# A hybrid recurrent layer on eight cores: the 256-token sample tile placed among the state-only tiles, with activations of its own, other ring slots, four buffers for the output weights, and the last down projection block by block

## The chip, the cores and the metric
The program runs on all 8 cores of one Trainium2 chip. Each core works on its own inputs; the cores don't exchange data. The metric is the device time in microseconds of the slowest core; lower is better.

## The reference
One layer over prompt frames (4 x 4096 x 1024) and frames of running streams (32 x 64 x 1024), float32 in and out:

```python
h = rms_norm(x, norm1_g)
g_b, g_c, x_a, x_l, g_l = split(h @ w_in)            # 1024 -> 5 x 512
out_a = g_b * conv3_causal(g_c * x_a)
out_b = rg_lru(conv4_causal(x_l) + b) * gelu(g_l)     # h_t = a_t*h_{t-1} + b_t
x = x + concat([out_a, out_b]) @ w_out                # 1024 -> 1024
x = x + square(relu(rms_norm(x, norm2_g) @ w_up)) @ w_down   # 1024 -> 4096 -> 1024
y = rms_norm(x, norm_f_g)
```

The new conv buffers and recurrent states are outputs too.

## The kernel before, in words
**Tiles.** Two cores share a prompt stream of 4096 frames, 2048 each. Because the second half needs the recurrent state of the first, every core runs four state-only tiles L0 to L3 of 512 tokens over the first 2048 frames: norm, the xL quarter of the input projection, conv and recurrence, no more. A flag zeroes their result on the cores of the first half. Then come four full tiles M0 to M3 of 512 tokens, and last S, 256 tokens of the core's four running streams. `chain = Ls + Ms + [Ss]` (L571) is the order of loads, norms and recurrences.

**Weights.** They come in float32 as 84 chunks of 128 x 1024: 20 for the input projection (12 to 15 are xL, 16 to 19 gL), 32 up, 32 down. `g_conv` (L509) issues them from GpSimd's DMA queue, which converts to bfloat16. The first 20 land in on-chip memory: 12 to 15 in the last four ring slots, the others in the memory that later holds the MLP's activations uT (`first`, L496); SyncE's queue writes them back to the scratch `wscr` in HBM (`g_back`). L tiles and M0 use these resident copies. The 64 others go from HBM to HBM, into `wscr`. Whatever isn't resident is loaded from `wscr` into a ring of R = 12 slots by SyncE's queue just ahead of its matmuls (`PER`, L461). The output weights are loaded by four DMAs that all write one buffer object `wout_b` (L520), so each waits for the one before it.

**Order.** Nothing here is scheduled on the chip. The program is planned when it is built: each piece of work is a Python generator (a strand) that yields its instructions with estimated durations, and `Weaver.run` (L325) always emits the instruction that could start earliest by its model, the lower `prio` number breaking ties. The result is one fixed instruction order for each engine and queue. An engine that waits holds all that stands behind it. The model knows a latency between engines (LAT), takes 5.2 us per MB for conversions, and keeps six of them open (PACE). Conversions have the priority number 500, the last in a tie.

**One full tile.** `g_norm` squares with a sum on ScalarE, scales on VectorE, transposes on TensorE (L602) and writes hT. `g_mb` does the recurrent half by four channel blocks: projection, four conv operations on VectorE, two gate matmuls (L703), sigmoids by exp and ln on ScalarE, products on GpSimd, the scan (L732; L742 for S, four streams of 64); `g_gl` the gelu. `g_ma` does the conv half. Eight mix pieces feed `g_out` (L829), whose result is added to x; the second norm follows. `g_mlp` then runs 32 up chunks (L869), squared relu on ScalarE and VectorE or GpSimd, and two down halves of 16 chunks (L877), each for all token blocks at once; `g_epi` adds, norms and stores. It waits for the MLP of the tile before it ("mlp" + prev.name). Two hb buffers, three hT, one mix, one uT, eight x blocks and eight PSUM banks are shared by all tiles.

Of the kernel before, what the change touches and what calls it, by code (L numbers as in the profile page):

```python
# [7 lines left out]
AF = mybir.ActivationFunctionType  # L8
# [3 lines left out]
D = 1024  # L12
EPS = 1e-6
R = 12
# [169 lines left out]
class Weaver:  # L184


    LAT = 0.08
    SLACK = 0.8
    PACE = {"cv": 6}

# [151 lines left out]
def build_program():  # L342
# [19 lines left out]
    with ExitStack() as es:  # L362
        S = Sched(nc, es)
        for name, n in (("ring", R), ("x", 8), ("cv", 24), ("wb", 4), ("par", 6), ("st", 8), ("sto", 2)):
            S.dma_pool(name, n)
# [11 lines left out]
        hb = sb("hb", [128, 2 * D], BF16)  # L377
        hb_b = [Buf("hb%d" % i) for i in range(2)]
# [6 lines left out]
        uT_b = [Buf("uT%d" % i) for i in range(32)]  # L385
        rl = sb("rl", [128, 3 * 512], BF16)
# [3 lines left out]
        for q in range(NT):  # L390
            rig = sb("t_rig%d" % q, [128, 3 * 512])
            d_ = {"rig": rig, "r": rig[:, 0:512], "i": rig[:, 512:1024], "x2": rig[:, 1024:1536]}
            for n in ("xc", "a", "gl"):
# [3 lines left out]
            for n in ("r", "i", "x2", "xc", "a", "gl", "xb", "xcb"):  # L397
                d_["b_" + n] = Buf("%s%d" % (n, q))
            Tset.append(d_)
        Aset = []  # L400
        for q in range(1):
            d_ = {"tA": sb("a_tA%d" % q, [128, 512]), "pb": sb("a_pb%d" % q, [128, 516]), "ya": sb("a_ya%d" % q, [128, 512])}
            for n in ("tA", "pb", "ya"):
                d_["b_" + n] = Buf("%s%d" % (n, q))
            Aset.append(d_)
# [33 lines left out]
        P_x, P_hb, P_hT, P_T, P_A = Slots(range(8)), Slots(range(2)), Slots(range(NHT)), Slots(range(NT)), Slots(range(1))  # L439
        P_bank, P_rl, P_stat = Slots(range(8)), Slots(range(3)), Slots(range(6))  # L440
        rstate = {"i": 0}
# [19 lines left out]
        def PER(dur, mk, rd_, wr_, chunk):  # L461
            def load():
                s_ = rstate["i"] % R
                rstate["i"] += 1
                ap = ring[:, s_ * 1024:(s_ + 1) * 1024]
                S.dma("sp", ap, wscr[chunk], [scr_b[chunk]], [ring_b[s_]], "ring")
                return ap, ring_b[s_]
            return ("op", "pe", dur, mk, rd_, wr_,
                    {"peek": lambda: (ring_b[rstate["i"] % R], None), "scr": scr_b[chunk], "load": load})
# [522 lines left out]
```

How the kernel before makes its waits and increments, by code:

```python
            def f(e):  # L139
                for waits, fns, inc in self.prog[name]:
                    for k, v in waits:
                        e.wait_ge(self.sem[k], v)
                    ins = None
                    for fn in fns:
                        ins = fn(e)
                    if inc is not None:
                        ins.then_inc(self.sem[inc[0]], inc[1])
```

## Time and profile before
| | |
|---|---|
| three runs | 994.92, 996.16, 1012.6 us (median 996.16) |
| profiled execution | 998.38 us |
| its span, slowest core | 996.8 us (cores 985.8 to 996.8) |
| TensorE matmul busy | 829.7 us, 83% |
| VectorE busy | 511.2 us, 51% |
| ScalarE busy | 439.6 us, 44% |
| GpSimd busy | 313.7 us, 31% |
| DMA | 163.41 MB, mean 164 GB/s |
| chain that ended last | TensorE 63%, issue 10%, DMA 9%, VectorE 9% |

The page divides the span into 40 slices of about 25 us; each digit is a share in tenths:

```profile
PE   1641454765699999999999999899999999999893
DVE  3892898786565651023756434374542448421301
PEclk9775676887889999999999999999999999999997
DMA  9998899896976525559554346855245687455991
```

PE is TensorE's matmuls, DVE VectorE, PEclk the clock that TensorE was granted, DMA the busy share of the 16 DMA engines. The first eleven slices hold the state-only tiles and M0's projections, the rest the MLPs with the next tile's projections woven in, the last two or three S.

### The profile page before, as it was taken

Reading aid. Unit: us, or ns where it says so; the run is one execution under the profiler, and the core shown is the slowest. Engines: PE = TensorE matmul, PEld = TensorE weight load, DVE = VectorE, ACT = ScalarE, POOL = GpSimd, SP = SyncE. Lnnn points to the kernel's source line nnn. Section 1 sums busy time; section 2 is a strip of 40 time slices with the busy share of each in tenths; the row PEclk is TensorE's granted clock in tenths of the full one; section 3 lists DMA queues with packets and bytes.
Section 4 is the critical chain, followed back from the end, with each engine's and each line's share of the span. In section 5 each row is a group of like instructions: output and inputs, shape, how many; then the busy total and the mean of one; then the engine's idle time right before and its main releaser. Section 6 shows DMA issues by size and latency. Waiting matters only on the chain.

```text
span 996.8 us, 15031 instructions; the slowest of 8 cores (985.8 to 996.8 us)
## 1 busy us (share of the span) xinstructions
PE 829.7 (83%) x4200; PEld 401.4 (40%) x4200; DVE 511.2 (51%) x695; ACT 439.6 (44%) x816; POOL 313.7 (31%) x454
## 2 busy tenths in 40 slices
PE   1641454765699999999999999899999999999893
PEld 1210221322344444444444444444444455544751
DVE  3892898786565651023756434374542448421301
ACT  3682784885339631025493203448320448200411
POOL 3341566568025711003164002227400235200400
PEclk9775676887889999999999999999999999999997
DMA  9998899896976525559554346855245687455991
GB/s 222 238 252 210 151 157 141 101 126 87 109 131 182 149 64 147 154 154 281 174 147 134 89 119 183 261 137 150 74 138 137 201 238 202 125 166 151 293 312 70
DMA packets 74418, 163.41 MB, mean 164 GB/s; under 512 B 9440, under 2 KB 9568, under 8 KB 73312
## 3 DMA queue, kind: packets, MB, share of 16 engines
q1 hardware_dynamic: 60768, 110.19, 39.4%
q0 software_dynamic: 8240, 33.82, 21.8%
q10 hardware_dynamic: 5328, 18.43, 6.3%
q8 instruction: 36, 0.59, 0.2%
q14 instruction: 46, 0.38, 0.1%
HBM read 172.05 MB, written 31.52 MB: 204 GB/s over the span
## 4 chain that ended last, share of the span: by engine, by line
PE 63%; issue 10%; DMA 9%; DVE 9%; ACT 4%; POOL 3%; ACTq 1%; DVEq 0%; POOLq 0%; SPq 0%
PE ps L877 24%; PE ps L869 18%; PE ps L638 10%; PE ps L829 6%; DMA sb_wout<-wout 4%; ACT sb_t_rig L472 2%; DMA yp<-sb_xsl 2%; DVE sb_t_xc L483 2%; PE ps L602 2%; POOL sb_t_rig L475 2%; PE ps L634 2%; DMA sb_xsl<-xl 2%; DMA sb_ring<-wscr 1%; DVE sb_t_xc L732 1%; DVE sb_t_xc L480 1%
## 5 line engine op out<-in xcount | busy, mean ns | idle before, releaser
L869 PE MATMUL ps<-sb_hT,sb_ring 128*128 128x512 bf16 (+1 forms) x1280 | 262.3, 362 | 5.2 <-DMA sb_ring<-wscr 3.1
L877 PE MATMUL ps<-sb_ring,sb_uT 128*128 128x512 bf16 x1152 | 254.2, 379 | 1.2 <-DVE sb_xsl L475 1.2
L475 POOL TENSOR_TENSOR sb_uT<-sb_rl 128x512 bf16<-128x512 bf16 (+1 forms) x80 | 81.9, 1024 | 422.7 <-ACT sb_stat L472 281.6
L472 ACT ACTIVATE sb_hb<-sb_xsl 128x1024 bf16<-128x1024 f32 x70 | 73.6, 1051 | 300.9 <-DVE sb_xsl L475 208.2
L869 PEld LDWEIGHTS ps<-sb_hT,sb_ring 128*128 128x128 bf16 x1280 | 125.9, 99 | 127.0 <-issue 9.8
L877 PEld LDWEIGHTS ps<-sb_ring,sb_uT 128*128 128x128 bf16 x1152 | 112.2, 98 | 134.5 <-issue 1.5
L475 DVE TENSOR_TENSOR sb_xsl<-ps,sb_xsl 128x512 f32<-128x512 f32 (+1 forms) x57 | 45.0, 827 | 209.3 <-PE ps L877 173.1
L472 ACT ACTIVATE sb_rl<-ps 128x512 bf16<-128x512 f32 (+1 forms) x160 | 88.1, 553 | 107.9 <-PE ps L869 82.5
L638 PE MATMUL ps<-sb_hT,sb_ring 128*128 128x512 bf16 (+1 forms) x640 | 129.6, 352 | 0.9 <-DVE sb_mix L475 0.9
L602 PE MATMUL ps<-sb_identb,sb_hb 128*128 128x128 bf16 x416 | 37.8, 251 | 77.8 <-DVE sb_hb L479 72.6
L475 DVE TENSOR_TENSOR sb_uT<-sb_rl 128x512 bf16<-128x512 bf16 (+1 forms) x80 | 38.3, 480 | 110.6 <-ACT sb_rl L472 96.7
L483 DVE SCALAR_TENSOR_TENSOR sb_t_xc<-sb_t_xb,sb_par,sb_t_xc 128x512 f32<-128x512 f32 (+1 forms) x108 | 87.2, 811 | 3.2
L638 PEld LDWEIGHTS ps<-sb_hT,sb_ring 128*128 128x128 bf16 x640 | 62.3, 98 | 62.0 <-issue 2.7
L472 ACT ACTIVATE sb_t_rig<-sb_t_rig 128x512 f32<-128x512 f32 (+4 forms) x92 | 75.7, 841 | 13.9 <-DVE sb_t_rig L483 12.4
L472 ACT ACTIVATE sb_t_rig<-sb_t_rig,sb_cst 128x1024 f32<-128x1024 f32 (+3 forms) x72 | 71.4, 1007 | 6.8 <-DVE sb_t_rig L479 3.8
L829 PE MATMUL ps<-sb_wout,sb_mix 128*128 128x512 bf16 x288 | 64.7, 385 | 11.1 <-DVE sb_mix L475 11.1
L475 DVE TENSOR_TENSOR sb_hT<-ps,sb_par 128x1024 bf16<-128x1024 bf16 x52 | 63.4, 1220 | 16.5 <-PE ps L602 15.2
L732 DVE TENSOR_TENSOR_SCAN sb_t_xc<-sb_t_a,sb_h_p,sb_t_rig 128x512 f32<-128x512 f32 x32 | 51.3, 1603 | 39.2 <-POOL sb_t_rig L475 39.2
L602 PEld LDWEIGHTS ps<-sb_identb,sb_hb 128*128 128x128 bf16 x416 | 31.9, 113 | 93.1 <-issue 88.1
L703 PE MATMUL ps<-sb_t_xcb,sb_wbd 128*128 128x512 bf16 (+1 forms) x72 | 28.1, 443 | 45.9 <-DVE sb_t_xcb L488 34.1
L475 POOL TENSOR_TENSOR sb_t_rig<-sb_t_rig 128x512 f32<-128x512 f32 (+1 forms) x36 | 45.2, 1255 | 38.0 <-ACT sb_t_rig L472 37.6
L472 ACT ACTIVATE sb_t_rig<-ps,sb_der 128x512 f32<-128x512 f32 (+1 forms) x72 | 46.8, 660 | 19.0 <-PE ps L703 11.9
(71 smaller groups left out, 744.6 us busy)
## 6 DMA issues: line engine op xcount, KB each, us to landing
sb_ring<-wscr SPq DMA_DIRECT2D x400, 256.0 KB, 2.9
wscr<-wall POOLq DMA_DIRECT2D x64, 256.0 KB, 9.4
sb_xsl<-xl ACTq DMA_DIRECT2D x16, 512.0 KB, 26.4
sb_xsl<-xp ACTq DMA_DIRECT2D x16, 512.0 KB, 10.2
yp<-sb_xsl POOLq DMA_DIRECT2D x16, 512.0 KB, 7.2
sb_uT<-wall POOLq DMA_DIRECT2D x16, 256.0 KB, 39.0
wscr<-sb_uT SPq DMA_DIRECT2D x16, 256.0 KB, 10.9
sb_wout<-wout POOLq DMA_DIRECT2D x4, 512.0 KB, 5.6
```

Of the source, the lines that this page charges most:

```text
L472: return OP("act", dur, lambda e: e.activation(out=out, in_=in_, func=func, **kw), rd_, wr_)
L475: return OP(eng, dur, lambda e: e.tensor_tensor(out=out, in0=in0, in1=in1, op=op), rd_, wr_)
L480: return OP(eng, dur, lambda e: e.tensor_scalar(out=out, in0=in0, scalar1=s1, scalar2=s2, op0=op0, op1=op1), rd_, wr_)
L483: return OP("dve", dur, lambda e: e.scalar_tensor_tensor(out=out, in0=in0, scalar=scalar, in1=in1, op0=op0, op1=op1), rd_, wr_)
L602: yield PE(0.55, [lambda e, kc=kc: e.transpose(out=pb[:, kc * 128:(kc + 1) * 128], in_=hb_ap[:, kc * 128:(kc + 1) * 128], identity=identb[ ...
L634: lambda e, kc=kc: e.matmul(out=bank_ap(b, N), lhsT=ap[:, kc * 128:(kc + 1) * 128], rhs=hT[:, kc * 512 + col0:kc * 512 + col0 + N], start= ...
L638: lambda e, kc=kc: e.matmul(out=bank_ap(b, N), lhsT=slot[:, kc * 128:(kc + 1) * 128], rhs=hT[:, kc * 512 + col0:kc * 512 + col0 + N], star ...
L703: yield PE(0.25, [lambda e, gi=gi, b=b: e.matmul(out=bank_ap(b, N), lhsT=wbd[:, (gi * 4 + c) * 128:(gi * 4 + c + 1) * 128], rhs=T["xcb"][: ...
L732: yield OP("dve", 1.35, lambda e: e.tensor_tensor_scan(out=h, data0=a, data1=i_, initial=h0_p[:, c:c + 1], op0=ALU.mult, op1=ALU.add), [T[ ...
L829: yield PE(4 * 0.217, [lambda e, kc=kc, half=half, b=b, j=j: e.matmul(out=bank_ap(b), lhsT=mix[:, kc * 512 + j * 128:kc * 512 + (j + 1) * ...
L869: lambda e, kc=kc: e.matmul(out=bank_ap(b, N), lhsT=slot[:, kc * 128:(kc + 1) * 128], rhs=h2[:, kc * 512:kc * 512 + N], start=(kc == 0), s ...
L877: lambda e, i=i, j=j: e.matmul(out=bank_ap(bs[j]), lhsT=uT[:, (2 * kp + i) * 512 + j * 128:(2 * kp + i) * 512 + (j + 1) * 128], rhs=slot[: ...
```

## The change
S becomes the third tile of the chain, between L1 and L2, and its output projection and MLP come ahead of M0's. It gets an activation memory uS of its own, since uT still holds resident weights then, and uses these resident weights for its projection. Room is made by a ring of 8 slots instead of 12, and by sharing buffers: gl with xb, ya with tA; the squares write a junk buffer, and hb becomes three. The ring list starts with 4 slots; eight slots in uS join it after S's MLP, and the last four (xL weights until then) after M0's projection. Loads in the ring list have 16 semaphores. The output weights get four buffer objects, are issued after the twentieth chunk, and each group of `g_out` waits for its own quarter and its own two mix pieces. Chunks 16 to 19 are issued among the others. A full tile takes its second hT right after its first. M3's second down half runs block by block: block 0 loads and holds the 16 chunks, blocks 1 to 3 reuse them. The planner's LAT, some durations, and the time allowed between a conversion and its ring load (MARGIN) are other numbers.

```diff
-R = 12
+R = 8
-    LAT = 0.08
+    LAT = 0.15
+    MARGIN = 15.0
-        issue = max(self.t["sp"], slot_b.tw, slot_b.tr + self.LAT, scr.tw + self.LAT) + 0.06
+        issue = max(self.t["sp"], slot_b.tw, slot_b.tr + self.LAT, scr.tw + self.MARGIN) + 0.06
...
-        for name, n in (("ring", R), ...
+        for name, n in (("ring", 16), ...
+        slots = [(ring[:, i * 1024:(i + 1) * 1024], ring_b[i]) for i in range(R - 4)]
-        wout_b = Buf("wout")
+        wout_b = [Buf("wout%d" % i) for i in range(4)]
+        uS = sb("uS", [128, 32 * 256], BF16)
+        uS_b = [Buf("uS%d" % (i // 4)) for i in range(32)]
...
+            d_["gl"] = d_["xb"]
+            d_["b_gl"] = d_["b_xb"]
...
+            d_["ya"] = d_["tA"]
+            d_["b_ya"] = d_["b_tA"]
...
             def load():
+                ap, buf = slots.pop(0)
+                slots.append((ap, buf))
+                S.dma("sp", ap, wscr[chunk], [scr_b[chunk]], [buf], "ring")
+                return ap, buf
...
-                if chunk == 19:
+                if chunk == 3:
                     for hf in range(4):
                         yield DMA("pool", wout[:, hf * 2048:(hf + 1) * 2048], wout_d[:, hf * 2048:(hf + 1) * 2048], [],
-                                  [wout_b], "cv", 1.05)
+                                  [wout_b[hf]], "cv", 1.05)
...
-        Ss = mk_tile("S", "S", xs, 0, 256, 4, 60, ys, 0)
-        chain = Ls + Ms + [Ss]
+        Ss = mk_tile("S", "S", xs, 0, 256, 4, 1.5, ys, 0)
+        chain = [Ls[0], Ls[1], Ss, Ls[2], Ls[3]] + Ms
...
-                if not t.lean and t is not Ms[0]:
-                    yield tok("h2got" + chain[ti - 1].name)
...
+                if not t.lean:
+                    (t.h2,) = yield get(P_hT)
+                    W.mark("h2got" + t.name)
 
         def g_hfree(t):
             yield tok("proj" + t.name, t.nproj)
             W.put(P_hT, [t.h1])
+            if t is Ms[0]:
+                slots[0:0] = [(ring[:, i * 1024:(i + 1) * 1024], ring_b[i]) for i in range(R - 4, R)]
...
-            if t.lean or t is Ms[0]:
+            if t.lean or t is Ms[0] or t is Ss:
                 ap, bufs = first[oc]
...
-                        ... list(mix_b) + [wout_b], [bank_b[b] for b in bs])
+                        ... [mix_b[2 * g], mix_b[2 * g + 1], wout_b[g]], [bank_b[b] for b in bs])
...
+                if t is Ms[3] and half == 1:
+                    held = []
+                    for kp in range(16):
+                        yield PER(2 * 0.217, lambda slot, kp=kp, bs=bs: held.append(slot) or [
+                            lambda e, i=i: e.matmul(out=bank_ap(bs[0]), lhsT=u_ap(t, 2 * kp + i, 0, 128), rhs=slot[:, i * 512:(i + 1) * 512],
+                                                    start=(kp == 0 and i == 0), stop=(kp == 15 and i == 1)) for i in range(2)],
+                            [u_buf(t, 2 * kp), u_buf(t, 2 * kp + 1)], [bank_b[bs[0]]], CH_DOWN + 16 + kp)
+                    W.spawn(g_epi(t, 0, bs[0], 1), t.prio + 8)
+                    for j in range(1, t.J):
+                        yield PE(32 * 0.217, [lambda e, kc=kc, j=j, bs=bs: e.matmul(
+                            out=bank_ap(bs[j]), lhsT=u_ap(t, kc, j * 128, 128), rhs=held[kc // 2][:, (kc % 2) * 512:(kc % 2 + 1) * 512],
+                            start=(kc == 0), stop=(kc == 31)) for kc in range(32)], list(uT_b) + [b_ for _, b_ in slots], [bank_b[bs[j]]])
+                        W.spawn(g_epi(t, j, bs[j], 1), t.prio + 8)
+                    continue
...
+            if t is Ss:
+                slots[0:0] = [(uS[:, i * 1024:(i + 1) * 1024], uS_b[4 * i]) for i in range(8)]
...
-        order = [12, 13, 14, 15] + [8, 4, 0, 9, 5, 1, 10, 6, 2, 11, 7, 3, 16, 17, 18, 19] + list(range(CH_UP, NCHUNK))
+        order = [12, 13, 14, 15] + [16, 8, 4, 0, 17, 9, 5, 1, 18, 10, 6, 2, 19, 11, 7, 3] + list(range(CH_UP, NCHUNK))
...
-        for t in Ms + [Ss]:
+        for t in [Ss] + Ms:
             W.spawn(g_out(t), t.prio)
             W.spawn(g_mlp(t, prev, 0, 0), 100 + chain.index(t))
```

## Rows read from the trace of the kernel before
**Rows 1.** Span and mean granted TensorE clock of the slowest core.
```profile
core 1: 996.8 us, clock 0.921
```
**Rows 2.** Engines by stage: us, busy (count), clock, DMA share, GB/s.
```profile
0.00:275.20 275.20, 137.34 (x664) 62.87 (x665) 199.56 (x257) 168.57 (x296) 131.03 (x216) 0.76 0.93 163
440.90:609.60 168.70, 164.76 (x809) 76.12 (x808) 82.35 (x105) 70.63 (x128) 44.19 (x52) 1.00 0.55 157
780.40:919.40 139.00, 137.96 (x747) 71.43 (x745) 60.06 (x107) 50.78 (x112) 33.15 (x52) 1.00 0.64 183
```
**Rows 3.** DMA queues, 0 to 300 us: packets, MB, share of 16 engines.
```profile
q0 software_dynamic: 5648, 24.39, 64.1%
q10 hardware_dynamic: 3888, 13.19, 14.6%
q1 hardware_dynamic: 5723, 10.44, 12.3%
```
**Rows 4.** DMA queues, 250 to 275 us.
```profile
q0 software_dynamic: 335, 2.77, 100.1%
```
**Rows 5.** DMA queues, 955 to 980 us.
```profile
q1 hardware_dynamic: 3303, 6.00, 76.1%
```
**Rows 6.** Engines in three stretches of the first stage (columns as rows 2).
```profile
20.00:246.00 226.00, 115.48 (x536) 50.48 (x536) 177.56 (x225) 152.34 (x255) 117.18 (x176) 0.73 0.92 166
72.40:94.20 21.80, 4.88 (x18) 2.02 (x18) 5.61 (x8) 8.06 (x14) 0.04 (x1) 0.58 0.97 237
246.00:275.20 29.20, 19.99 (x112) 10.76 (x113) 16.05 (x17) 8.62 (x24) 4.56 (x12) 0.79 0.98 109
```
**Rows 7.** Timeline of GpSimd and VectorE, 94 to 98 us.
```profile
94.16 0.59 POOL L103 DMA_DIRECT2D sb_wout<-wout  x1 [21.76 <-DMA sb_wout<-wout]
...
97.56 1.28 DVE L732 TENSOR_TENSOR_SCAN sb_t_xc<-sb_t_a,sb_h_p,sb_t_rig 128x512 f32<-128x512 f32 x1 [19.45 <-POOL sb_t_rig L475]
```
**Rows 8.** Chain that ended last: start, us, what.
```profile
385.64 55.25 PE ps L877 x256
...
815.88 5.24 PE ps L638 x48
...
863.22 6.91 PE ps L829 x32
...
929.18 12.77 DMA sb_ring<-wscr
...
952.51 27.64 PE ps L877 x128
```
**Rows 9.** Timeline of GpSimd, 985 to 988 us.
```profile
985.78 0.59 POOL L103 DMA_DIRECT2D ys<-sb_xsl  x1 [31.80 <-DVE sb_xsl L483]
987.27 0.53 POOL L103 DMA_DIRECT2D ys<-sb_xsl  x1 [0.89 <-DVE sb_xsl L483]
```
**Rows 10.** VectorE groups by shape: count, busy us, mean ns, idle before.
```profile
L483 DVE SCALAR_TENSOR_TENSOR sb_t_xc<-sb_t_xb,sb_par,sb_t_xc 128x512 f32<-128x512 f32 x96 | 80.4, 841 | 2.7
...
L483 DVE SCALAR_TENSOR_TENSOR sb_t_xc<-sb_t_xb,sb_par,sb_t_xc 128x256 f32<-128x256 f32 x12 | 6.8, 573 | 0.4
```
**Rows 11.** DMA issues, us to landing: whole span, 50 to 51, 100 to 125.
```profile
sb_ring<-wscr SPq DMA_DIRECT2D x400, 256.0 KB, 2.9
...
sb_uT<-wall POOLq DMA_DIRECT2D x1, 256.0 KB, 39.3
...
sb_ring<-wscr SPq DMA_DIRECT2D x6, 256.0 KB, 39.2
sb_wout<-wout POOLq DMA_DIRECT2D x2, 512.0 KB, 5.4
```
**Rows 12.** DMA queues, 125 to 150 us.
```profile
q0 software_dynamic: 272, 2.25, 71.4%
q1 hardware_dynamic: 448, 0.82, 15.1%
```
**Rows 13.** Timeline of GpSimd, 235 to 300 us.
```profile
243.31 6.71 POOL L103 DMA_DIRECT2D wscr<-wall  x13
```

More of the change, by code:

```diff
@@ L363, in build_program @@
         S = Sched(nc, es)
-        for name, n in (("ring", R), ("x", 8), ("cv", 24), ("wb", 4), ("par", 6), ("st", 8), ("sto", 2)):
+        for name, n in (("ring", 16), ("x", 8), ("cv", 24), ("wb", 4), ("par", 6), ("st", 8), ("sto", 2)):
             S.dma_pool(name, n)
@@ L385, in build_program @@
         uT_b = [Buf("uT%d" % i) for i in range(32)]
+        uS = sb("uS", [128, 32 * 256], BF16)
+        uS_b = [Buf("uS%d" % (i // 4)) for i in range(32)]
+        for i in range(1, 32):
+            if i % 4:
+                uS_b[i] = uS_b[i - 1]
+        junk = sb("junk", [128, 1024], BF16)
+        junk_b = Buf("junk")
         rl = sb("rl", [128, 3 * 512], BF16)
@@ L462, in load @@
             def load():
[L463 to L467, printed above, removed]
+                ap, buf = slots.pop(0)
+                slots.append((ap, buf))
+                S.dma("sp", ap, wscr[chunk], [scr_b[chunk]], [buf], "ring")
+                return ap, buf
             return ("op", "pe", dur, mk, rd_, wr_,
-                    {"peek": lambda: (ring_b[rstate["i"] % R], None), "scr": scr_b[chunk], "load": load})
+                    {"peek": lambda: (slots[0][1], None), "scr": scr_b[chunk], "load": load})
         def ACT(dur, out, in_, func, rd_, wr_, **kw):
@@ L699, in g_mb @@
                 yield CP("pool", 0.4, soT_p3[:, c, 2:5], xb3[:, 0, L:L + 3], [xbb], [soT_p_b])
+            if not t.lean:
+                W.spawn(g_gl(t, c, T, N), t.prio)
             r, i_, a, x2 = T["r"][:, 0:N], T["i"][:, 0:N], T["a"][:, 0:N], T["x2"][:, 0:N]
@@ L877, in g_mlp @@
                         lambda e, i=i, j=j: e.matmul(
-                            out=bank_ap(bs[j]), lhsT=uT[:, (2 * kp + i) * 512 + j * 128:(2 * kp + i) * 512 + (j + 1) * 128],
+                            out=bank_ap(bs[j]), lhsT=u_ap(t, 2 * kp + i, j * 128, 128),
                             rhs=slot[:, i * 512:(i + 1) * 512], start=(kp == 0 and i == 0), stop=(kp == 15 and i == 1))
-                        for i in range(2) for j in range(t.J)], [uT_b[2 * kp], uT_b[2 * kp + 1]], [bank_b[b] for b in bs],
+                        for i in range(2) for j in range(t.J)], [u_buf(t, 2 * kp), u_buf(t, 2 * kp + 1)], [bank_b[b] for b in bs],
                         CH_DOWN + 16 * half + kp)
@@ L899, in g_epi @@
             sbf = stat_b[ks]
-            yield ACT(1.24, hb[:, kh * D:(kh + 1) * D], x_ap, AF.Square, [x_buf], [sbf, hb_b[kh]], accum_out=ss)
-            W.put(P_hb, [kh])
+            yield ACT(1.24, junk[:], x_ap, AF.Square, [x_buf], [sbf, junk_b], accum_out=ss)
             yield ACT(0.3, ln, ss, AF.Ln, [sbf, cst_b], [sbf], scale=1.0 / D, bias=cst[:, 1:2])
@@ L924, in build_program @@
         prev = None
-        for t in Ms + [Ss]:
+        for t in [Ss] + Ms:
             W.spawn(g_out(t), t.prio)
```

46 lines of the change are left out of this document (22 added, 24 removed).

## The prediction
> **What bounds the kernel now.** I began with the span by core: the slowest core takes 996.8 us at a granted clock of 0.921 [rows 1]. The profiled execution took 998.38 us, 2.2 above the median of the three runs (996.16); the sum below is made against the span, 996.8, with 1.6 us around it, and 2.2 is taken off at the end.
>
> Then the engine table by stage [rows 2]. From 275.2 us on TensorE hardly stops: 164.76 busy of 168.70 in one tile's period, clock 1.00. There only TensorE work counts. Before 275.2 TensorE is busy 137.34 of 275.20 us, while the DMA engines stand at 0.93. The table of the DMA queues says what fills them [rows 3]: over the first 300 us the conversion queue q0 took 64.1% (192 us: 84 weight chunks, the output weights, the small block-diagonal ones), the x loads on q10 14.6% (44 us), q1 12.3% (37 us: 20 chunks written back, and the first ring loads). Alone, q0 holds the engines 100.1% of 25 us for 2.77 MB [rows 4], that is 10.6 chunks, 2.36 us each; ring loads alone move 6.00 MB in 76.1% of 25 us [rows 5], 23 chunks, 0.83 us each.
>
> VectorE is the other limit ahead of 275 us: 177.56 busy of the 226 us from 20 to 246 [rows 6], with one hole. In it GpSimd waits 21.76 us at its queue for the first quarter of the output weights to land before it may issue the second (one buffer, four writers), and the scan on VectorE stands 19.45 us behind it [rows 7]. The DMA share in that hole is 0.97 [rows 6].
>
> **What the change takes out of the end.** The 256-token tile runs last now. After the last 512-token tile's MLP ends at 919.37, it has its up matmuls, with a 12.77 us wait for a ring load among them, and 128 down matmuls of 27.64 us, up to 980.15: 60.8 us [rows 8]. Its projection (160 matmuls at 5.24/48 = 0.109 us: 17.5) and output projection (6.91) [rows 8] lie in the period 780.4 to 919.4. That period is 139.0 [rows 2]; an MLP alone is 256 up and 256 down matmuls, 55.25 for either [rows 8], 110.5; so the small tile takes 28.5 there, transposes and gates included. Removed behind 275.2: 60.8 + 28.5 = 89.3 us.
>
> What remains from the start of the first MLP to the end of the last: 919.4 - 275.2 - 28.5 = 615.7 us.
>
> **The tail.** From 980.2 to 996.8 two token blocks go through add, norm and store. The second store issues 1.5 us behind the first [rows 9]. Block by block, the last 512-token tile leaves one block: 16.6 - 1.5 = 15.1 us. Its block 0 uses sixteen ring slots in 32 matmuls (6.9 us), its fill is 16 x 0.83 = 13.3 us; but half 0 hands over a slot every 8 matmuls (1.73 us), so all but the last have been filled before. I put this at 0; were nothing prefetched it would cost 13.3 - 6.9 = 6.4 us. A gain beyond the 1.5 is excluded, the matmuls being as many.
>
> **What it adds at the front.** Call T the moment at which the first 512-token tile's MLP starts, 275.2 now. It must now wait for the small tile's whole MLP, in the program's order. T has two lower limits.
>
> By DMA: the small tile's MLP reads all 64 up and down chunks, so all 84 conversions come first, and 64 ring loads. Engine time up to T: q0 192, x loads 44 + 3.5 for the tile's own two (44/25 each), writebacks 20 x 0.93 = 18.6 and 64 loads x 0.83 to 0.93 (37 us over the 40 transfers of its 10.44 MB) = 53 to 60. That is 311 to 318; the engines begin some 2 us in. So T is at least 313. At the 0.93 that the stage keeps up now, with 314 in the middle, T = 338.
>
> By VectorE: a 512-token tile costs it 82.35 us [rows 2]. A 256-wide multiply-add takes 573 ns against 841 [rows 10], 0.68, so the small tile costs about 56 us. Outside the hole VectorE is busy 172 of 204 us, 84%; 56/0.84 = 67. Today's 246, less 20 for the hole, plus 67, plus 29.2 for the output projection and norm up to the MLP [rows 6]: T = 322.
>
> TensorE has room: the tile's 60.8 - 12.8 + 28.5 = 76.5 us, at a mean clock of 0.76 [rows 2] some 100, against 138 idle. So DMA is later, and I take **T = 338**. The hole's removal is then worth nothing: DMA ran at 0.97 through it. Both ends: 313 (engines never idle), and upwards 275.2 + 89.3 + about 20 = 385, if nothing at all overlaps and the DMA's delay comes on top.
>
> **Smaller edits.** gelu's buffer shares xb's: its copy waits for the conv chain, 4 ops of about 0.8 us, in 20 channel instances; 12 of them lie under TensorE in the full periods, eight at the front, over three sets: at most 9 us, under T's DMA limit. tA/ya share, junk, third hb: all on engines with cover; 0, and 3 us either way. Ring of 16 instead of 12: a steady period leaves TensorE idle for 3.9 us in all [rows 2]; 0 to -5 over the run, taken as 0. Only four slots serve the small tile: four loads of 0.83 are 3.3 us against a landing of 2.9 [rows 11]; 0. Two of the next tile's x loads now wait for the small tile's stores; there are 110 us of MLP to cover them. Output weights behind the twentieth chunk, planner margins: an order, no work. The early gelu weights only exchange places among 20 chunks, but the small tile needs all twenty, and the last is issued between 50 and 51 us and lands 39.3 us on, at 90 [rows 11]; TensorE, idle at that time today, stands there again.
>
> **Sum.** 338 + 615.7 + 15.1 = 968.8; with 1.6 around and 2.2 off: **968 us**, 2.8% below 996.16. A difference of 2% (19.9 us) is about what a measurement of this kernel tells from none; faster needs T below 346.
>
> **The rivals.**
> *DMA never idles.* T = 313 to 325, 943 to 955 us. For it: the 100.1% behind 250 us [rows 4]. Against: 0.92 as the mean from 20 to 246 us [rows 6], so lulls are usual. Chance 0.15.
>
> *Ring loads starve, and TensorE's order passes it on.* Six ring loads issued between 100 and 125 us landed after 39.2 us, against 2.9 as a rule [rows 11]. Beside them q0 moved packets of 8.3 KB (2.25 MB in 272), q1 of 1.8 KB (0.82 MB in 448) [rows 12]: about 1.05 us and 0.13 us of an engine's time each (71.4% and 15.1% of 16 x 25 us). If engines alternate, a chunk of nine small packets per engine waits out nine large ones, some 10 us. TensorE holds the small tile's matmuls in one order with the state tiles', so those wait too, and GpSimd, which issues the conversions, with them. That drains q0 again, so it regulates itself. With a fraction of the waits not refilled, T is 350 to 385, 980 to 1015 us: within 2%. Chance 0.22.
> The Trainium skill, "DMA: Bandwidth & Descriptors", section "Queues, rings and completion order", says that each DMA engine goes round the queues that have work, one packet at a time. By that rule the small ring packets lose to large conversion packets, as this rival has it; the 39.2 us agree.
>
> *The same wait, with GpSimd far ahead: slower.* If GpSimd's conversions are issued well ahead of TensorE, q0 stays full for 64 x 2.36 = 151 us from about 111 (the twentieth chunk at 90, four quarters of the output weights at 5.4 [rows 11]). Only 15 loads pass until 262, and the state tiles behind them stand still; VectorE then has about half of its 199.6 + 56 us left, 128, at 84% 152: T = 414, 1044 us. It decides from T = 386 on, that is 48 us of such standing beyond my forecast. For: from 243.31 us GpSimd issued 13 conversions in one go [rows 13]. Against: GpSimd's own arithmetic hangs on the same tiles. Chance 0.13.
>
> *The planner doesn't interleave* (the small MLP comes as a block after the first full tile's output): T near 370, 1000 us; counted in the second rival.
>
> **How the numbers follow.** Forecast 0.50, of which 0.07 lies over 976; full DMA 0.15; starvation 0.22; blocked 0.13. Faster 0.58, within 2% 0.29, slower 0.13. The range runs from the full-DMA case, 942, to 1000, in the middle of the second rival: about 0.2 is left out.
>
> **What would show it.** The first 512-token tile's up matmuls starting near 338 rather than 275; DMA share at 0.93 or more up to there; no up or down matmul group of the small tile behind it; 616 us from there to the last MLP matmul; 15 us of tail; no GpSimd wait on the output weights. Long TensorE waits on ring loads between 110 and 300 us would be the second or third rival. I am wrong if TensorE's periods grow, or if T comes under 313.

## The result and the profile after

Four runs of the changed kernel: 982.99, 985.79, 986.1, 987.31 us, median 985.94; four of the kernel before beside them, median 997.33. The ratio is 0.989 (95% interval 0.9854 to 0.9926): faster by 1.1%, less than the 2% counted as faster. The forecast was 968 us, 2.8% faster; 985.94 lies in its range of 942 to 1000. Runs in which the cores of a die show a lower granted clock take longer by some per cent and stand in no ratio here; where a kernel had hardly any other run, I give one undisturbed run, which has no interval (e3, e4, e5, e14, e15), or the spans of the cores at full clock (e2, e16, e17).

The profiled run took 982.99 us. First the span and clock of its slowest core, to be held against [rows 1]:

```profile
core 5: 981.4 us, clock 0.926
```

Then the engine table by stretch, which answers [rows 2]. Columns: stretch, its length, busy us of TensorE's matmuls, weight loads, VectorE, ScalarE and GpSimd (instructions in brackets), granted clock, DMA share, GB/s.

```profile
0.00:359.70 359.70, 226.63 (x1281) 124.91 (x1282) 236.68 (x352) 206.53 (x384) 153.84 (x264) 0.82 0.89 171
0.00:300.00 300.00, 168.08 (x964) 96.12 (x965) 194.97 (x306) 177.58 (x332) 136.97 (x247) 0.78 0.96 172
300.00:359.70 59.70, 58.55 (x319) 28.78 (x317) 41.71 (x47) 28.95 (x53) 16.87 (x18) 1.00 0.52 165
359.70:967.15 607.45, 604.22 (x2921) 278.64 (x2918) 270.48 (x339) 234.71 (x428) 155.44 (x189) 1.00 0.52 158
967.15:981.40 14.25, 0.00 (x0) 0.00 (x0) 1.98 (x2) 1.65 (x4) 0.53 (x1) 0.65 0.11 43
```

The span falls into T = 359.7 (the start of M0's MLP), 607.45 of full tiles, 14.25 of tail. The forecast had 338 + 615.7 + 15.1. So T is 21.7 late, the middle 8.25 short, the tail 0.85 short: 12.6 in all, 981.4 against 968.8. And T is two stages: 300 us in which the DMA engines stand at 0.96 and TensorE does 168.08, then 59.7 in which DMA is at 0.52 and TensorE does 58.55. Over the whole of T the DMA share is 0.89, where the forecast asked for 0.93 or more.

The chain that ended last (start, length, what; some of its longer pieces) shows the same seam; it answers [rows 8]. A DMA piece in it is the time in which a transfer on the chain was under way. It is not the idle time of an engine, which can work on something else meanwhile.

```profile
159.25 24.71 DMA sb_xsl<-xp
213.40 15.40 DMA sb_ring<-wscr
242.85 14.11 DMA sb_ring<-wscr
280.44 12.56 DMA sb_ring<-wscr
332.72 13.97 PE ps L841 x64
353.66 6.04 PE ps L909 x28
359.70 27.64 PE ps L887 x128
...
939.52 6.91 PE ps L897 x32
946.43 20.73 PE ps L902 x96
```

Up to 293 us it runs through DMA landings, after it through TensorE. No MLP group of S stands at the end any more; the last lines are M3's block 0 (L897) and its three other blocks (L902). By form, the matmuls of the 59.7 us (busy, mean ns, idle before):

```profile
L909 PE MATMUL ps<-sb_ring,sb_uS 128*128 128x512 bf16 x128 | 29.1, 379 | 0.0
L841 PE MATMUL ps<-sb_wout,sb_mix 128*128 128x512 bf16 x64 | 14.0, 379 | 0.3 <-DVE sb_xsl L486 0.3
L647 PE MATMUL ps<-sb_hT,sb_uT 128*128 128x512 bf16 x48 | 11.2, 379 | 0.8 <-DVE sb_hT L486 0.8
```

That is all of S's down projection, M0's output projection and a part of M0's projections. The down projection can't start earlier: it needs all 32 up chunks, and the last of them is used at 304 us. The DMA queues up to 300 us (packets, MB, share), with the ring loads' median time to landing, answer [rows 3] and [rows 11]:

```profile
q0 software_dynamic: 5648, 24.39, 63.9%
q1 hardware_dynamic: 7635, 13.69, 16.3%
q10 hardware_dynamic: 3888, 13.19, 15.5%
...
sb_ring<-wscr SPq DMA_DIRECT2D x33, 256.0 KB, 8.8
```

The DMA sum was right: 0.96 x 300 + 0.52 x 59.7 = 319 us of engine time before T, forecast 311 to 318. But the last 31 us of it are spread over 59.7 us beside TensorE's work, so it is not DMA that ends at T; it is TensorE.

The last views are of waits (waited for: total us, times, longest). GpSimd's list no longer has the wait on the output weights [rows 7]. TensorE waits for ring loads, and SyncE's queue, which issues them, waits for TensorE's up matmuls (L887) to free a slot:

```profile
PE ps L887 <- DMA sb_ring<-wscr: 24.0, 11, 8.5
...
SPq L142 <- PE ps L887: 70.3, 32, 14.0
```

S's up matmuls run from 202.6 to 304 us: 32 chunks in 101 us, 3.2 us each. Here are the engines in that stretch, and below them, from e8 (the small tile behind L3, when one conversion was still to be issued), the same 32 chunks in 77 us, 2.4 each:

```profile
202.60:304.00 101.40, 73.19 (x463) 43.24 (x464) 61.61 (x101) 58.59 (x106) 47.48 (x77) 0.83 0.85 155
```

```profile
260.20:337.50 77.30, 70.53 (x461) 44.61 (x462) 45.71 (x63) 42.24 (x85) 27.87 (x35) 0.93 0.54 133
```

TensorE's work is nearly the same (73.19 and 70.53). Its idle time is 28.2 us in the first stretch, 24.0 of them waits on ring loads, and 6.8 in the second. Two things hold these loads up, and no run parts them. The engines still have the conversions to do (24 issued from 200 to 300 us), though at a share of 0.85 they are not full. And S has only four ring slots: a load can't be issued before a slot is free, and then takes 8.8 us to land instead of the 2.9 of [rows 11]. Four slots of which each is bound for at least these 8.8 us give a chunk every 2.2 us at best, by an estimate from these two numbers; any time that a freed slot or a landed chunk waits for its turn comes on top.

### The profile page after: what moved, and what is told of

The parts are those of the page before. It is cut to its first block, busy times and chain, and to the rows that moved or that the text cites. A ratio compares the mean times of both kernels' runs of the same rounds, so it can differ in the third digit from the quotient of the medians.

```text
span 981.4 us, 14902 instructions; the slowest of 8 cores (972.5 to 981.4 us)
## 1 busy us (share of the span) xinstructions
PE 830.9 (85%) x4200; PEld 403.6 (41%) x4200; DVE 509.1 (52%) x693; ACT 442.9 (45%) x816; POOL 309.8 (32%) x454
## 4 chain that ended last, share of the span: by engine, by line
PE 70%; DMA 17%; issue 5%; DVE 4%; ACT 3%; POOL 1%; ACTq 0%; DVEq 0%; POOLq 0%; SPq 0%
PE ps L887 22%; PE ps L909 22%; PE ps L651 11%; DMA sb_ring<-wscr 6%; PE ps L841 6%; DMA sb_xsl<-xp 5%; PE ps L647 5%; DMA sb_xsl<-xs 3%; PE ps L902 2%; ACT sb_t_rig L483 2%; DMA sb_xsl<-xl 2%; PE ps L613 1%; PE ps L716 1%; DVE sb_t_xc L494 1%; DMA yp<-sb_xsl 1%
## 5 line engine op out<-in xcount | busy, mean ns | idle before, releaser
L483 ACT ACTIVATE sb_junk<-sb_xsl 128x1024 bf16<-128x1024 f32 x70 | 73.6, 1052 | 294.6 <-DVE sb_xsl L486 239.1
L887 PE MATMUL ps<-sb_hT,sb_ring 128*128 128x512 bf16 (+1 forms) x800 | 158.8, 355 | 26.3 <-DMA sb_ring<-wscr 24.0
L486 POOL TENSOR_TENSOR sb_uT<-sb_rl 128x512 bf16<-128x512 bf16 x64 | 71.9, 1123 | 330.2 <-ACT sb_stat L483 243.2
L887 PEld LDWEIGHTS ps<-sb_hT,sb_ring 128*128 128x128 bf16 x800 | 79.2, 101 | 100.6 <-issue 31.4
L887 PE MATMUL ps<-sb_hT,sb_uS 128*128 128x512 bf16 x480 | 107.5, 382 | 0.0
L909 PE MATMUL ps<-sb_uS,sb_uT 128*128 128x512 bf16 x480 | 107.0, 379 | 0.0
L909 PE MATMUL ps<-sb_ring,sb_uT 128*128 128x512 bf16 x416 | 93.2, 379 | 0.0
L613 PE MATMUL ps<-sb_identb,sb_hb 128*128 128x128 bf16 x416 | 37.5, 249 | 45.6 <-DVE sb_hb L490 35.2
L483 ACT ACTIVATE sb_t_rig<-sb_t_rig,sb_cst 128x1536 f32<-128x1536 f32 (+4 forms) x72 | 71.7, 1003 | 6.3 <-DVE sb_t_rig L490 3.7
L887 PEld LDWEIGHTS ps<-sb_hT,sb_uS 128*128 128x128 bf16 x480 | 47.2, 99 | 56.5 <-issue 1.1
L647 PE MATMUL ps<-sb_hT,sb_uT 128*128 128x512 bf16 (+2 forms) x320 | 56.1, 324 | 11.9 <-DVE sb_hT L486 8.8
```

Source lines behind the costliest of these rows:

```text
L483: return OP("act", dur, lambda e: e.activation(out=out, in_=in_, func=func, **kw), rd_, wr_)
L486: return OP(eng, dur, lambda e: e.tensor_tensor(out=out, in0=in0, in1=in1, op=op), rd_, wr_)
L613: yield PE(0.55, [lambda e, kc=kc: e.transpose(out=pb[:, kc * 128:(kc + 1) * 128], in_=hb_ap[:, kc * 128:(kc + 1) * 128], identity=identb[ ...
L647: lambda e, kc=kc: e.matmul(out=bank_ap(b, N), lhsT=ap[:, kc * 128:(kc + 1) * 128], rhs=hT[:, kc * 512 + col0:kc * 512 + col0 + N], start= ...
L887: lambda e, kc=kc: e.matmul(out=bank_ap(b, N), lhsT=slot[:, kc * 128:(kc + 1) * 128], rhs=h2[:, kc * 512:kc * 512 + N], start=(kc == 0), s ...
L909: lambda e, i=i, j=j: e.matmul(out=bank_ap(bs[j]), lhsT=u_ap(t, 2 * kp + i, j * 128, 128), rhs=slot[:, i * 512:(i + 1) * 512], start=(kp = ...
```

## The experiments

**How to read them.** T itself needs a chain for each run; where I compare many, I give the first squared relu of M0 on VectorE, for all eight cores, which starts 3 to 6 us after T (before: 279 to 282; changed: 355 to 363). I call it R. An interval in brackets is a 95% one. The diffs are shortened; "..." and [12..15] stand for what is left out.

| kernel | ratio to before | R, us |
|---|---|---|
| changed | 0.989 [0.9854, 0.9926] | 355-363 |
| e1 changed, 1/8 of each MLP conversion | 0.9522 [0.95, 0.9545] | 321-325 |
| e2 before, 1/8 of each MLP conversion | cores at full clock 988-996 us | 281-285 |
| e3 changed, padded scratch | 986.45 us | 355-361 |
| e4 before, padded scratch | 995.81 us | 279-284 |
| e5 before, four wout buffers | 981.04 us | 265-269 |
| e6 changed, one wout buffer | 1.0 [0.9956, 1.0045] | 366-378 |
| e7 changed, S last | 1.0001 [0.994, 1.0062] | 298-302 |
| e7b changed, S last, gated | 0.9959 [0.9945, 0.9973] | 276-283 |
| e8 changed, S behind L3 | 0.9989 [0.9953, 1.0025] | 367-374 |
| e10 changed, no block order | 0.9953 [0.9936, 0.9971] | 353-362 |
| e11 before, four wout, shared gl | 0.9823 [0.9801, 0.9845] | 266-272 |
| **e12 before, four wout, planner numbers** | **0.9743 [0.9719, 0.9767]** | 257-259 |
| e14 e12 + sharing, ring 16, block order | 982.38 us | 265-270 |
| e15 e12 + order of conversions | 969.47 us | 258-261 |
| e16 e12 + shared gl + norms | cores at full clock 994-1002 us | 283-288 |
| e17 e7b, old order of conversions | cores at full clock 985-996 us | 279-284 |
| e18 changed, old norms | 1.0108 [1.0081, 1.0135] | 372-392 |
| e19 changed, two hb buffers | 1.0012 [0.9985, 1.004] | 364-378 |

### Are the conversions the bound? (e1, e2)
```diff
-yield DMA("pool", wscr[chunk], wall[chunk], ...)
+yield DMA("pool", wscr[chunk][0:16, :], wall[chunk][0:16, :], ...)   # MLP chunks only; ring loads read input-projection chunks
```


> The changed kernel with seven eighths of each up and down chunk's conversion left out (16 rows of 128 are converted; the ring loads read input-projection chunks of the same size in their place, so the MLP's values are others); all orders the same. Theory A (DMA traffic of the conversions sets T, the start of the first full tile's MLP, 359.7 us in the changed kernel; 64 x 2.2 x 7/8 = 123 us of DMA time go): x loads and ring loads land in under 6 us, T falls by 35 us or more to at most 325, run at 0.96 of the changed kernel or less. Theory B (the order and the work on VectorE set T): T stays over 345, run at 0.985 or more of the changed kernel's time.

> The kernel before with the same seven eighths of the up and down conversions left out. Theory A for this one: its T (275.2) falls little, by under 15 us, since no MLP has to read the chunks before T and its hole at the output weights lies ahead of the conversions; ratio to before 0.985 to 1.0. If DMA had bound the first stage here too, T would fall by 40 us or more and the ratio would be 0.96 or less.

In the changed kernel T falls from 359.7 to 321.7 (span 948.5). e1's queues and landings up to 300 us, then its engines up to T and in the last 41.7 us before it:

```profile
q0 software_dynamic: 5648, 9.71, 23.4%
...
sb_ring<-wscr SPq DMA_DIRECT2D x59, 256.0 KB, 3.6
```

```profile
0.00:321.70 321.70, 219.58 (x1281) 122.88 (x1282) 240.93 (x352) 205.54 (x384) 154.80 (x264) 0.86 0.60 144
280.00:321.70 41.70, 40.55 (x217) 19.31 (x216) 25.82 (x28) 13.44 (x25) 4.78 (x7) 1.00 0.58 167
```

So the conversions' traffic was worth 38 us of T. Theory A held, though the time came to 0.963 of the changed kernel's (0.9522 over 0.989) and not to 0.96 or less. The edit both frees DMA time and lets a ring load land in 3.6 us instead of 8.8, so it does not say which of the two gave the 38 us. T stops next to the forecast's VectorE limit of 322, but its last 41.7 us are TensorE's again (40.55 busy), so the agreement is no proof of that limit. In the kernel before, DMA drops to half and nothing moves (e2's engines up to 275 us):

```profile
0.00:275.00 275.00, 137.63 (x637) 61.84 (x648) 195.58 (x252) 165.65 (x288) 130.67 (x216) 0.74 0.50 114
```

Its first stage was not bound by the conversions' DMA time, though its DMA engines stood at 0.93: the share showed that they were in use, not that anything waited for them.

### Do small ring packets lose to large ones? (e3, e4)
```diff
-wscr = nc.dram_tensor("wscr", [NCHUNK, 128, 1024], BF16).ap()
+wscr = nc.dram_tensor("wscr", [NCHUNK, 128, 1088], BF16).ap()[:, :, 0:1024]
```


> The changed kernel with the scratch's rows 1088 elements apart instead of 1024, so that a converting DMA's destination is 2 KB rows and not one run; nothing else. Theory P (the conversions' 8 KB packets keep the 2 KB packets of ring loads and the 4 KB ones of x loads waiting, each turn 1.05 us): packets of 2 KB or less on q0, x loads of the full tiles land in 12 us instead of 24.6 and ring loads in 5 instead of 8.8 during the conversions, T falls from 359.7 to 335 to 345, ratio to the kernel before 0.965 to 0.98. Theory Q (only the sum of DMA time counts): landings and T stay within 5 us, ratio 0.985 to 0.995. If small packets cost the conversions throughput, T grows.

> The kernel before with the same padded scratch rows. By either theory it gains little, as no load that the first stage needs in 109 to 250 us meets the conversions except twelve ring loads that are used after 275 us: ratio 0.995 to 1.005. A loss beyond 1% would mean that padded rows make ring loads or conversions slower.

The padded rows cut the conversions' packets to less than half their size. Over the first 300 us the median ring load landed later, not sooner:

```profile
q0 software_dynamic: 12816, 24.39, 68.2%
...
sb_ring<-wscr SPq DMA_DIRECT2D x34, 256.0 KB, 12.8
```

But that median hides two stretches. From 100 to 200 us, where the conversion queue is full, loads landed much sooner with small packets. The changed kernel first, e3 below it:

```profile
sb_xsl<-xp ACTq DMA_DIRECT2D x6, 512.0 KB, 24.6
sb_ring<-wscr SPq DMA_DIRECT2D x4, 256.0 KB, 45.0
```

```profile
sb_xsl<-xp ACTq DMA_DIRECT2D x6, 512.0 KB, 17.4
sb_ring<-wscr SPq DMA_DIRECT2D x6, 256.0 KB, 16.7
```

So the packet mechanism of the second rival shows itself in the loads that stand beside a full conversion queue. It is not what sets T: S's up matmuls began at 193.9 instead of 202.6 us, but later loads took longer, the up matmuls ended within 2 us of where they had, and T was 358.1 against 359.7. That the stage ends at the same time although landings moved both ways speaks for the total of DMA time, theory Q, without showing it alone. R of the kernel before did not move either.

### The output weights' four buffers (e5, e6)
```diff
-wout_b = Buf("wout")
+wout_b = [Buf("wout%d" % i) for i in range(4)]      # e5, with each quarter's readers; e6 the reverse
```


> The kernel before with four buffer objects for the output weights and nothing else. Since leaving out seven eighths of the conversions left its T at 277 us, DMA doesn't bind its first stage, so the 21.8 us wait of GpSimd should come back in full. Theory A: T falls by 15 to 22 us to 253 to 260, ratio 0.978 to 0.985. Theory B (the recorded step: DMA runs at 0.97 through the hole, the work behind it only waits elsewhere): T falls by under 5 us, ratio 0.995 to 1.0.

> The changed kernel with one buffer object for the output weights again. Theory A (its T is set by the DMA queues until 300 us and by TensorE behind): GpSimd waits over 20 us before 110 us but T grows by under 8 us, ratio to before 0.985 to 1.0. Theory B (the front is a chain of work and every wait in it counts): T grows by 15 us or more, ratio 1.0 to 1.01.

Worth some 15 us in the kernel before (R 279 to 282, now 265 to 269; 981.04 us) and 1.1% in the changed one. The forecast had put the hole at nothing, since DMA ran at 0.97 through it. With e2 the reason is plain: DMA was not what the stage waited for. In e6 the wait itself is back, at 11.8 us, and theory B held, with R 366 to 378. It costs in the changed kernel too, because GpSimd issues the conversions: from 100 to 150 us the DMA share is 0.80 in e6 and 1.00 in the changed kernel, so the wait leaves the DMA engines idle.

```profile
POOL sb_wout L103 <- DMA sb_wout<-wout: 11.8, 1, 11.8
```

### Where S stands (e7, e7b, e8)
```diff
-chain = [Ls[0], Ls[1], Ss, Ls[2], Ls[3]] + Ms
+chain = Ls + Ms + [Ss]        # e7; e8: Ls + [Ss] + Ms
+if not t.lean and t is not Ms[0]: yield tok("mix" + chain[ti - 1].name, 8)   # e7b alone
```


> The changed kernel with the 256-token tile last again and everything else kept: four buffers for the output weights, shared gl/xb and ya/tA, planner numbers, 16 ring slots (eight of them in the tile's own activation memory, from the start; the tile uses the large one), the last tile's second down half block by block. Theory A (the move itself gives about nothing, since it puts 84 us on T, 275 to 360, for 89 us at the end; the measured 1.1% is the output weights): T 253 to 262, 720 us from there, ratio 0.975 to 0.99, at or below the changed kernel. Theory B (the move is what gains): T near 275, ratio 0.995 to 1.005.

> The changed kernel with the 256-token tile behind the fourth state-only tile instead of the second. Theory A (DMA until 300 us, then the TensorE work left over): the MLP of the small tile starts later, when more chunks are converted, ring-load waits fall, but all its TensorE work lies later; T 350 to 375, ratio 0.98 to 1.0. Theory C (the early place costs since x loads of the full tile and the state tiles wait behind it): T falls under 345, ratio under 0.98.

> The changed kernel with the 256-token tile last, all else kept as in e7_last_after, and the rule of the kernel before put back that a full tile's first norm waits until the mixer pieces of the tile before it are complete. In e7_last_after, which lacked it, work of the second full tile stood ahead of the first one's output projection. Reference: the kernel before with four output-weight buffers has T about 15 us earlier than before and ratio about 0.983. Theory A (the edits that come with the move cost nothing by themselves): T 255 to 265, ratio 0.975 to 0.985. Theory B (shared gl/xb or the planner's numbers cost at the front): T 272 or more, ratio 0.99 or more; then the move itself gains 1% over this kernel.

With S last again, all other edits kept and the gate (e7b), R falls by some 80 us, and the time rises only from 0.989 to 0.9959: the move by itself brings 0.7%, about 7 us, and a part of that is block order that suits M3 and not S (e14). Two state-only tiles later costs 1% (e8). e7 leaves out the gate, and the planner ran the second full tile's mixer ahead of the first one's output projection. Both tiles share one mix buffer, and e7's prompt output is not the layer's; e7b, which has the gate, is the one to compare with.

### Sharing and planner numbers (e11, e12)
```diff
+d_["gl"] = d_["xb"]                                              # e11, gelu spawned behind the conv chain
-LAT = 0.08                                                       # e12
+LAT = 0.15
+MARGIN = 15.0      # scr.tw + MARGIN in the ring load's due time; seven durations of VectorE and GpSimd as in the change
```


> The kernel before with four buffers for the output weights, and gelu's buffer shared with xb (its strand started behind the conv chain), nothing else. If sharing costs (recorded: at most 9 us, under cover), T is 3 to 9 us later than with the four buffers alone and the ratio 0.986 to 0.993; if it is free, within 0.981 to 0.986.

> The kernel before with four buffers for the output weights, and the planner's numbers of the changed kernel (latency 0.15, 15 us between a conversion and its ring load, the longer VectorE and GpSimd durations), nothing else. If the numbers order the front better, T is 3 us or more earlier than with the four buffers alone, ratio under 0.981; if worse, over 0.987; recorded as no work, so 0.981 to 0.986.

Sharing costs nothing. The planner numbers gain 0.8% (0.9823 to 0.9743), with R at 257 to 259; with them and four buffers, the kernel before beats the changed one by 1.5%. In its first 258 us TensorE does 150.55 us of work; the kernel before did 129.26 in the same stretch:

```profile
0.00:258.00 258.00, 150.55 (x676) 66.13 (x677) 199.85 (x259) 173.38 (x297) 130.90 (x216) 0.75 1.00 174
```

### Block order at the end (e10, e14)
```diff
-if t is Ms[3] and half == 1:
+if False and half == 1:       # e10; e14 puts the block order of the change on S, the last tile of e12
```


> The changed kernel with the last tile's second down half for all four blocks at once, as in the other tiles. Recorded: the block order gives 1.5 us, since the last epilogue has one block and not two; against all four blocks at once, three more adds, squares and final multiplies lie behind the last matmul, about 3 x 1.3 on VectorE and 3 x 1.24 on ScalarE beside each other, so 4 to 6 us longer behind the last matmul, ratio 0.993 to 0.996 against 0.989. If ring loads for block 0 had cost something, its loss would be smaller.

> The kernel before with four output-weight buffers, the planner numbers of the change, gl in xb and ya in tA (to make room), a ring of 16 slots, and the last half of S's down projection one token block after the other. Theory 1 (the gain of block order is the work behind the last matmul and needs nothing else): about 6 us less than the version with four buffers and planner numbers alone (ratio 0.974), so ratio 0.967 to 0.970, about 965 us, first squared relu still at 257 to 260 us. Theory 2 (the longer ring lets later loads start earlier and collide with the loads of the first stage, or S's last blocks wait for 16 ring loads): ratio 0.974 or above.

Without it the changed kernel has 19.22 us behind its last matmul instead of 14.25, and loses 0.6%:

```profile
969.68:988.90 19.22, 0.00 (x0) 0.00 (x0) 7.53 (x8) 5.92 (x16) 2.19 (x4) 0.59 0.28 110
```

On S it does harm. Block 0 uses each loaded chunk in two matmuls, and the loads don't keep up. The end of e14's chain, then its engines there:

```profile
941.60 12.25 DMA sb_ring<-wscr
...
959.26 8.41 PE ps L889 x32
```

```profile
926.00:941.60 15.60, 14.77 (x99) 9.27 (x97) 1.17 (x4) 3.27 (x9) 3.06 (x5) 1.00 1.00 295
941.60:953.90 12.30, 11.36 (x44) 4.28 (x42) 1.29 (x2) 0.00 (x0) 0.00 (x0) 0.83 0.99 314
959.26:967.67 8.41, 8.41 (x33) 3.26 (x30) 1.98 (x2) 1.65 (x4) 0.59 (x1) 0.81 0.15 62
```

The DMA engines are full (1.00 and 0.99) while the half that runs block by block is fed. TensorE is idle for only about 1 us in each of the first two stretches, but its granted clock falls to 0.83 and 0.81 in the last ones. S's 128 down matmuls take 35.2 us on this core and 31.9 to 33.0 on cores 2 to 7, whose clock stays at 1.00; in e12 they take 27.8. e14's R is 8 us later too; whether the longer ring or ya's sharing does that was not told apart.

### What holds e7b back (e15, e16, e17), and the changed kernel (e18, e19)
e7b differs from e12 by about 20 us of R. Candidates were the order of the conversions and the norms.
```diff
-order = [12..15] + [8, 4, 0, 9, 5, 1, 10, 6, 2, 11, 7, 3, 16, 17, 18, 19] + ...      # e15 +, e17 -
+order = [12..15] + [16, 8, 4, 0, 17, 9, 5, 1, 18, 10, 6, 2, 19, 11, 7, 3] + ...
-(kh,) = yield get(P_hb); ACT(..., hb_ap, xap(k), AF.Square, ...)                       # e16 +, e18 -
+ACT(..., junk[:], xap(k), AF.Square, ...); ...; (kh,) = yield get(P_hb)                # three hb buffers; e19: two
```


> The kernel before with four output-weight buffers and the planner numbers, and the changed kernel's order of the conversions (16 to 19 interleaved among the first twenty, the output weights behind chunk 3). Theory C (this order is what costs the changed kernel's other edits their 15 to 20 us in the first stage: it puts the chunks that the state-only tiles need later): first squared relu at 270 us or more instead of 257 to 259, ratio 0.985 or above. Theory N (the norms' order and buffers cost it, not the chunks): first squared relu at 257 to 261, ratio 0.973 to 0.977.

> The kernel before with four output-weight buffers, the planner numbers, gl in xb, and the changed kernel's norms: three buffers of normalized rows taken after the square, which writes a buffer of its own. Theory N (norms of later tiles run ahead on ScalarE and VectorE and delay the multiplications that the scans need): first squared relu at 270 us or more, ratio 0.985 or above. Theory C: 255 to 261 us, ratio 0.971 to 0.977.

> The changed kernel with S last behind its gate, but with the kernel before's order of the conversions and the output weights behind chunk 19. Theory C: the whole difference to the kernel before with four buffers and planner numbers comes back: first squared relu at 257 to 263 us instead of 276 to 283, ratio 0.970 to 0.978 (with the block order 0.968). Theory N or any other: unchanged, 274 to 283 us, ratio 0.993 to 0.998.

The conversions' order is free (e15, e17). The norms, with gl in xb, which had cost nothing in e11, put R 25 us later in the kernel that has S last; its cores at full clock take 994 to 1002 us, where e12 as a whole took 969 to 974. Squares that need no hb buffer are planned ahead of the first tiles' multiplications. The first 50 us, e12 above and e16 below:

```profile
0.00:50.00 50.00, 20.75 (x110) 10.84 (x110) 29.44 (x47) 26.87 (x55) 17.92 (x44) 0.90 0.98 229
```

```profile
0.00:50.00 50.00, 14.74 (x91) 8.13 (x91) 25.26 (x44) 16.88 (x41) 13.69 (x38) 0.93 0.97 227
```

With the same 64 transposes, e16 has done 24 projection matmuls there instead of 40: 6 us less of TensorE work, and by 250 us 118.32 instead of 144.67. Theory N held and C fell. The norms are enough for e7b's 20 us, but e7b with the old norms was not run. So I expected the same gain in the changed kernel.

> The changed kernel, all of it, with the kernel before's norms alone: two buffers of normalized rows, taken before the square, which writes into them. Theory N (the norms' new order costs about 20 us in the first stage wherever the 256-token tile stands): first squared relu at 333 to 345 us instead of 355 to 363, ratio 0.965 to 0.975, so under or level with the best version (four buffers and planner numbers on the kernel before, 0.974). Theory B (with the tile moved, the first stage hangs on the sum of DMA time until 300 us and on TensorE's 60 us after it, so that an earlier start of the scans only moves the wait): 352 to 362 us, ratio 0.985 to 0.991.

> The changed kernel with two buffers of normalized rows instead of three, still taken after the square. If the third buffer is what lets the norms run ahead: the same as e18. If it is the square's own buffer (squares of later blocks no longer wait for a buffer and go ahead on ScalarE): first squared relu unchanged at 355 to 363 us, ratio 0.987 to 0.991.

Both theories of e18 fell: undoing the norms there makes R 14 to 35 us later, core by core. TensorE's order now has S's up matmuls 31 us earlier (171.5 us instead of 202.6). Their ring loads can't be there: the second of them was issued at 139.16 us and took 45.13 to land beside the conversions. The waits, the chain and one window of e18:

```profile
PE ps L887 <- DMA sb_ring<-wscr: 67.9, 11, 15.7
```

```profile
139.16 45.13 DMA sb_ring<-wscr
```

```profile
150.00:200.00 50.00, 9.03 (x57) 5.13 (x54) 14.28 (x21) 7.42 (x19) 3.82 (x8) 0.57 0.98 132
```

For 50 us TensorE has 9.03 of work, VectorE 14.28, while DMA is at 0.98: the small tile's loads hold up the state tiles. That is the second rival as written; how far its packets do it here was not tried (in e3 small packets brought such loads from 45.0 us to 16.7). e19 lies between: both parts of the norms' edit matter in this order.

## Why the prediction was right or wrong

**The sum of DMA time: right.** 311 to 318 forecast, 319 measured, q0 192 forecast and 191.7 measured.

**T as the later of two limits: the step that failed.** The prediction said "TensorE has room", 100 us of work against 138 idle, and dropped it. The amount was about right: up to T TensorE did 226.63, 89.3 more than the 137.34 before [rows 2]. The place was wrong. Up to 300 us it had done only 31 us more than in the whole stage before; the other 58.55 came behind the part that waits for DMA, not beside it. Half of them are S's down projection (29.1), the rest M0's own matmuls. The idle time lay where S's MLP matmuls could not be: before 202 us there were none to run, and from there to 304 an up chunk came every 3.2 us, in the time of its ring load. Two limits that bind one after the other add up in part: a bound per resource over a whole stage gives a floor of T (338 at 0.93, 313 at full use), and a work order with dependences stands above it. What the runs show: T ends on 59.7 us in which TensorE is busy for 58.55 and DMA stands at 0.52; with 7/8 of the MLP conversions gone T falls to 321.7 (e1); with S's up matmuls placed earlier it rises (e18). What stays open is why the first part lasts 300 us: the total of DMA time, or four slots with landings of 8.8 us.

**The four slots: a term put at nothing.** "Four loads of 0.83 are 3.3 us against a landing of 2.9; 0" took the landing of a full-tile period. Beside the conversions a load landed in 8.8 us, and TensorE waited 24.0 us for ring loads. With the conversions over they landed in 3.9 us, and the waits were 12.8, of which 9.0 lay ahead of the first up matmul (e8). More slots for S were not tried.

**A wait that was none.** The prediction reads 12.77 us in the chain [rows 8] as a wait of TensorE for a ring load and takes it off S's work. It is the time in which that load was under way. TensorE's own timeline there (start, length, instructions, idle time before them) has two waits, 3.1 us together:

```profile
939.78 1.03 PE L869 MATMUL ps<-sb_hT,sb_ring 128*128 128x256 bf16 x8 [1.80 <-DMA sb_ring<-wscr]
942.08 10.43 PE L869 MATMUL ps<-sb_hT,sb_ring 128*128 128x256 bf16 x80 [1.26 <-DMA sb_ring<-wscr]
```

So S's work at the end was 57.7 of the 60.8 us and not 48. The sum was 76.5 us of work for that reason, about 10 too few, and became 100 when it was divided by a clock of 0.76; 89.3 were measured. The two steps pulled in opposite directions, so that the amount came out near is in part luck.

**The DMA share: read wrongly in one place.** The hole at the output weights was put at nothing because DMA stood at 0.97; it was worth 15 us in the kernel before (e5) and 1.1% in the changed one (e6). e2 shows that the conversions' traffic did not bind that stage.

**The planner numbers: read wrongly.** "An order, no work" was priced at 0. They were worth 0.8% on the kernel before (e12), and an edit of the norms of the same sort, with gl's buffer shared, cost it some 25 us of R (e16). In a program whose order is fixed when it is built, an order is the price.

**The middle: 8.25 us too long.** The kernel before, from 275.2 to 919.4 us:

```profile
275.20:919.40 644.20, 634.67 (x3154) 300.74 (x3155) 293.05 (x409) 251.35 (x464) 168.36 (x216) 0.99 0.57 157
```

TensorE's idle time was 644.2 - 634.67 = 9.5 us; in the changed kernel 607.45 - 604.22 = 3.2. So 6.3 us are idle time gone, where I took 0 of "0 to -5"; 1.9 are the small tile's share, 30.45 of work and not 28.5.

**The tail: right.** 15.1 forecast, 14.25 measured. Block order is worth 5 us there (e10), against a last tile that ends on four blocks. The forecast's 1.5 is the same gain counted from S, which ended on two.

**Rivals.** The second had the time (980 to 1015) and the place (T 350 to 385), and TensorE's waits on ring loads, 24.0 us; its packets do delay loads, but T did not hang on them (e3). The forecast's own T of 338 did not come true, and 985.94 lies where this rival put it. The third did not occur: T stayed under 386, the point from which it decides. Full use of DMA (T 313 to 325) did not either.

**What the change is made of.** On the ratios: four output-weight buffers and planner numbers bring the kernel before to 0.974. With the norms and the other edits it stands at 0.996 (e7b), and moving S brings 0.989. The change's 1.1% hangs on more than one edit: taking back the move costs 0.7%, taking back the four buffers 1.1% (1.0, e6).

The version to keep is e12, 971.19 us median, with S last. Not tried: S early with a later place for its up matmuls in TensorE's order alone, or with more than four slots.

## What to carry to other kernels

When work moves into a stage with idle engines, ask for each piece when its inputs exist, and lay the limits end to end in that order before taking a maximum over them. A share of 0.93 on an engine proves use, not a bound: leave out the load and look (e2). A DMA piece in the chain is not a wait of that length either: look up the idle time of the engine that uses the data. And a median over a long stretch can hide two kinds of transfers (e3). And where the order of instructions is fixed at build time, buffer counts and cost numbers of the planner are edits of that order: time each by itself, in the version in which it will stand, since the same edit of the norms cost 25 us in one arrangement and gained 14 to 35 in the other (e16, e18).

## What was not expected of the hardware

- Cutting the conversions' packets to less than half (5648 to 12816 for 24.39 MB) made the ring loads issued from 100 to 200 us land in 16.7 us instead of 45.0, and left T unchanged (358.1 against 359.7); the median over 300 us rose from 8.8 to 12.8. The Trainium skill, "DMA: Bandwidth & Descriptors", section "Queues, rings and completion order", has each engine go round its queues one packet at a time, which would make them land sooner. The loads beside the full queue agree with it; the median over 300 us does not.
- At the end of e14 the 128 down matmuls took 35.2 us on the slowest core instead of 27.8, with TensorE idle for loads for only about 2 of them. The granted clock fell from 1.00 (its upper level, 2.4 GHz) to means of 0.83 and 0.81 there, after a stretch with TensorE busy for 14.77 of 15.60 us; on cores 2 to 7 it stayed at 1.00. Its last 32 matmuls took 8.41 us where 6.9 is usual at full clock.
